# The norm of the differential attention heads: its sum of squares in two fp32r products instead of one fp32 product and four small ones, and at a later place

### What is the reference?

```python
a = p[:, :, 0] - lam * p[:, :, 1]
d_out = einsum('bhqk,bhkd->bhqd', a, v)
...
d_out = rms_norm(d_out, diff_subln) * (1.0 - lambda_init)   # per head, over 128 columns
# rms_norm(x, g) = x * rsqrt(mean(x*x, -1) + 1e-6) * g
d_out = d_out * silu(dg)
...
x = x + einsum('bse,ed->bsd', concatenate([m_out, d_out]), w_out)
```

### Which lines change?

Four steps replace `square_sum`'s five products. `den_spread` no longer fills a tile with the scaled epsilon but writes four diagonal blocks of it, one per block of 128 tokens. VectorE adds this tile to the squares (`diff_sum`); ScalarE rounds the sum to a high part (`diff_high`); VectorE makes the low part (`diff_low`). TensorE then multiplies both by the fp32r matrix of minus ones, and `variance` scales by -1/128. In the instruction lists `square_sum`, `variance` and `first_root` come later in a round.

```diff
-                pe.wait_ge(dsq_ready, c // 2 + 1)
-                pe.wait_ge(rx_ready, c + 1)
-                pe.matmul(ps[:, OUT_BANK, :], ones[:, :], d_sq[:, :], start=True, stop=False, skip_group_check=True)
-                for b in range(TB):
-                    mm = pe.matmul(ps[:, OUT_BANK, b * P:(b + 1) * P], rx_d[:, b, :], ident[:, :], start=False,
-                                   stop=b == TB - 1, skip_group_check=True)
-                mm.then_inc(dss_ready, 1)
+                pe.wait_ge(dlo_ready, c // 2 + 1)
+                pe.matmul(ps[:, OUT_BANK, :], neg_ones[:, :], d_hi[:, :], start=True, stop=False, skip_group_check=True)
+                pe.matmul(ps[:, OUT_BANK, :], neg_ones[:, :], d_lo[:, :], start=False, stop=True, skip_group_check=True
+                          ).then_inc(dss_ready, 1)
...
                 if c + 2 < KC:
-                    square_sum(c)
                     value_half(c + 3, 0)
                     scores2(c + 2, 0)
                     transposes(c + 1, 1)
                     scores2(c + 2, 1)
+                    square_sum(c)
                     value_half(c + 3, 1)
...
-            square_sum(KC - 2)
             pe.wait_ge(g_drained, KC)
             out_chunks(0, 0, KC - 2)
+            square_sum(KC - 2)
             transposes(KC - 1, 1)
...
+            def diff_high(c):
+                act.wait_ge(dsum_ready, c // 2 + 1)
+                if c:
+                    act.wait_ge(d_final, c // 2)
+                act.activation(d_hi[:, :], d_sq[:, :], ACT.Copy).then_inc(dhi_ready, 1)
...
                 high_probs(c + 1, 0)
+                diff_high(c)
                 gate_sigmoid(c + 1)
                 split_unit(g_unit(c + 2))
                 gate_sigmoid(c)
                 exponentials(c + 2, 0)
+                exponentials(c + 2, 1)
                 first_root(c)
-                exponentials(c + 2, 1)
...
-                    dve.tensor_copy(rx_d[:, :, :], r).then_inc(rx_ready, 1)
+                    for b in range(TB):
+                        diag = ts(eps_diag[:, b, :], ident[:, :], den[:, 0, 0, b:b + 1], ALU.mult)
+                    diag.then_inc(rx_ready, 1)
...
+            def diff_sum(c):
+                dve.wait_ge(dsq_ready, c // 2 + 1)
+                dve.wait_ge(rx_ready, c + 1)
+                tt(d_sq[:, :], d_sq[:, :], eps_diag[:, :, :].rearrange("p b f -> p (b f)"), ALU.add).then_inc(dsum_ready, 1)
+            def diff_low(c):
+                dve.wait_ge(dhi_ready, c // 2 + 1)
+                low(d_lo[:, :], d_sq[:, :], d_hi[:, :]).then_inc(dlo_ready, 1)
...
-                ts(d_v[:, :], ps[:, OUT_BANK, :], 1.0 / P, ALU.mult).then_inc(dvar_ready, 1)
+                ts(d_v[:, :], ps[:, OUT_BANK, :], -1.0 / P, ALU.mult).then_inc(dvar_ready, 1)
...
                 den_spread(c + 1)
+                diff_sum(c)
                 slopes(c + 2)
                 value_low(c + 2)
-                variance(c)
                 low_probs(c + 1, 0)
+                diff_low(c)
                 biased(c + 2, 0)
                 biased(c + 2, 1)
+                variance(c)
                 value_drain(c + 3)
                 root(c)
```

More of the change, by code:

```diff
@@ L210, in two_layer_block @@
         d_sq = place("d_sq", [P, T], F32, y_at(4))
+        d_lo = place("d_lo", [P, T], F32R, y_at(4))
         d_y = place("d_y", [P, T], F32, y_at(0))
+        d_hi = place("d_hi", [P, T], F32R, y_at(0))
         bias_h = place("bias_h", [P, T], F32, at["vec"] + 4 * VEC["lambdas"])
@@ L222, in two_layer_block @@
         d_v = put("d_v", [P, T], F32)
-        rx_d = put("rx_d", [P, TB, P], F32)
+        eps_diag = put("eps_diag", [P, TB, P], F32)
         rx_m = put("rx_m", [P, TB, P], F32)
@@ L233, in two_layer_block @@
         rows_t = place("rows_t", [32, T], F32, at["d_v"])
-        rows = place("rows", [P, T], F32R, at["rx_d"])
+        rows = place("rows", [P, T], F32R, at["eps_diag"])
         sq_q = place("sq_q", [P, KC, T], F32, at["pt_hi"])
@@ L300, in two_layer_block @@
             sem("drs_ready"), sem("d_final"), sem("att2_final"), sem("mixed_ready"))
+        dsum_ready, dhi_ready, dlo_ready = sem("dsum_ready"), sem("dhi_ready"), sem("dlo_ready")
         pool_held, gap_zeroed = sem("pool_held"), sem("gap_zeroed")
@@ L1640, in _ @@
             high_probs(KC - 1, 0)
+            diff_high(KC - 2)
             gate_sigmoid(KC - 2)
@@ L2201, in den_spread @@
                 if is_diff(c):
-                    r = den[:, 0, 0, :].rearrange("p (b o) -> p b o", o=1).to_broadcast([P, TB, P])
-                    dve.tensor_copy(rx_d[:, :, :], r).then_inc(rx_ready, 1)
+                    for b in range(TB):
+                        diag = ts(eps_diag[:, b, :], ident[:, :], den[:, 0, 0, b:b + 1], ALU.mult)
+                    diag.then_inc(rx_ready, 1)
                 else:
```

### What did one profiled run look like?

How to read it: one execution, slowest core, us unless ns; L and a number is a source line. 1 busy time by engine, 2 the same in 40 slices (tenths; PEclk the granted TensorE clock), 3 DMA queues, 4 the chain that set the end, 5 groups by cost and what they waited for, 6 DMA issues and landing times.

```text
span 1034.7 us, 13901 instructions
## 1 busy us (share of the span) xinstructions
PE 1021.1 (99%) x5163; PEld 852.9 (82%) x5163; DVE 538.5 (52%) x903; ACT 463.9 (45%) x690; POOL 523.4 (51%) x303
## 2 busy tenths in 40 slices
PE   8999999999999999999999999999999999999998
PEld 7888888788888987888888888889988777877787
DVE  6799785554362775434434311004824176685831
ACT  6222345888753353223323232223454357576540
POOL 4444565933534423444444447446286544665562
PEclk9999999999999999999999999999999999999999
DMA  7233221111142313223222233333132211111112
GB/s 253 83 100 103 82 95 49 60 61 63 61 172 93 123 42 102 99 84 101 101 98 86 100 102 101 103 121 123 41 102 82 82 62 41 61 48 56 41 61 82
DMA packets 26403, 91.12 MB, mean 88 GB/s; under 512 B 3056, under 2 KB 3184, under 8 KB 26224
## 3 DMA queue, kind: packets, MB, share of 16 engines
q1 hardware_dynamic: 26352, 90.42, 26.0%
HBM read 88.31 MB, written 2.10 MB: 87 GB/s over the span
## 4 chain that ended last, share of the span: by engine, by line
PE 84%; DVE 7%; POOL 3%; issue 3%; ACT 2%; DMA 1%; SPq 0%; POOLq 0%; DVEq 0%; ACTq 0%
PE ps L458 25%; PE ps L460 24%; PE ps L459 24%; POOL w_lo L2338 2%; PE ps L918 2%; DVE s L2179 1%; PE ps L942 1%; PE ps L635 1%; DVE resid L1989 1%; POOL sp_lo L2394 1%; PE ps L629 1%; PE ps L615 1%; PE ps L584 1%; PE ps L587 1%; PE ps L593 1%
## 5 line engine op out<-in xcount | busy, mean ns | idle before, releaser
L2338 POOL TENSOR_TENSOR w_lo<-w_raw,w_hi 128x1024 fp32r<-128x1024 f32 x137 | 327.1, 2388 | 401.7 <-ACT w_hi L1121 348.9
L1121 ACT ACTIVATE w_hi<-w_raw 128x1024 fp32r<-128x1024 f32 x133 | 139.1, 1046 | 273.7 <-PE ps L460 273.7
L458 PE MATMUL ps<-a_hi,w_hi 128*128 128x512 f32 (+1 forms) x544 | 211.9, 390 | 1.9 <-POOL w_lo L2441 1.0
L460 PE MATMUL ps<-a_hi,w_lo 128*128 128x512 f32 (+1 forms) x544 | 207.0, 381 | 0.0
L459 PE MATMUL ps<-a_lo,w_hi 128*128 128x512 f32 (+1 forms) x544 | 206.8, 380 | 0.0
L458 PE MATMUL ps<-b_hi,w_hi 128*128 128x512 f32 x392 | 153.1, 390 | 0.8 <-POOL w_lo L2338 0.8
L460 PE MATMUL ps<-b_hi,w_lo 128*128 128x512 f32 x392 | 152.6, 389 | 0.0
L459 PE MATMUL ps<-b_lo,w_hi 128*128 128x512 f32 x392 | 152.5, 389 | 0.0
L458 PEld LDWEIGHTS ps<-a_hi,w_hi 128*128 128x128 f32 x544 | 102.3, 188 | 24.9 <-issue 2.4
L460 PEld LDWEIGHTS ps<-a_hi,w_lo 128*128 128x128 f32 x544 | 102.3, 188 | 20.1
L459 PEld LDWEIGHTS ps<-a_lo,w_hi 128*128 128x128 f32 x544 | 102.4, 188 | 18.7 <-issue 0.5
(11 more groups left out here) (347 smaller groups left out, 1803.1 us busy)
## 6 DMA issues: line engine op xcount, KB each, us to landing
w_raw<-weights SPq DMA_DIRECT2D x156, 512.0 KB, 3.3
resid<-x_t SPq DMA_DIRECT2D x8, 256.0 KB, 6.6
w_raw<-weights SPq DMA_DIRECT2D x8, 256.0 KB, 6.6
resid<-x_t SPq DMA_DIRECT2D x1, 2048.0 KB, 9.2
out_t<-out_sb SPq DMA_DIRECT2D x8, 256.0 KB, 2.0
vec<-vecs SPq DMA_DIRECT2D x1, 220.0 KB, 7.3
vec<-vecs SPq DMA_DIRECT2D x1, 4.0 KB, 1.8
```

The costliest lines, as they stand in the source:

```text
L458: pe.matmul(out, s_hi, m_hi, start=first, stop=False, skip_group_check=True)
L460: return pe.matmul(out, s_lo, m_hi, start=False, stop=last, skip_group_check=True)
L1121: act.activation(w_hi[:, k % 2, 0:width], w_raw[:, k, 0:width], ACT.Copy).then_inc(hi_ready, 1)
L2338: pool.tensor_tensor(w_lo[:, k % 2, 0:width], w_raw[:, k, 0:width], w_hi[:, k % 2, 0:width].bitcast(F32), ALU.subtract).then_inc(lo_ready, 1)
```

### How fast was the old version?

| quantity | before |
|---|---|
| median of 3 runs | 1036.38 us |
| profiled execution: its own time, its span | 1036.86 us, 1034.7 us |
| granted TensorE clock, mean | 1.00 |
| TensorE busy over the span | 1021.1 us (99%) |
| VectorE, ScalarE, GpSimd busy over the span | 538.5, 463.9, 523.4 us |
| window 880 to 920 us: TensorE, VectorE, ScalarE, GpSimd busy | 39.76, 27.87, 25.80, 25.85 us |
| window 960 to 1000 us: TensorE busy | 38.52 us |
| TensorE waits before the transposes (L942) on the joining of the probabilities (L2179), 840 to 1034 us | 1.6 us, 3 times, longest 1.2 |
| ScalarE waits for VectorE before the first two exponentials of the next differential chunk, round 2 | 0.38 and 0.47 us |
| ScalarE, one 128x512 operation; the two of `first_root` | 0.63; 0.62 and 0.63 us |

### What was predicted before the run?

The prediction took TensorE as nearly full, almost level with a VectorE chain releasing it in the first three rounds. From 1036.4 us, minus 1.6 gained in the last round, plus 1.4 lost before: 1036.2 us, range 1032.2 to 1040.0.

### What happened to the run time?

Change in run time: +0.28%.

The changed kernel takes 1039.41 us (median, 1039.09 to 1039.70) against 1036.48 us of the kernel before on the same chip: a ratio of 1.0028, 95% interval 1.0019 to 1.0036. It is slower by 2.9 us, though TensorE has less to do.

A forecast was written before the change was run, and what follows sets the result against it.

The forecast's parts named there:

- its list of what the change adds to VectorE: Each round: VectorE gets an addition and a low part, 0.7 us each; ScalarE separately gets a copy of 0.63 us.
- 1.4 us lost in the first three rounds: Rounds one to three: added work and GpSimd hold ScalarE and VectorE back, 0 to 1 us lost per round.
- 1.6 us gained in the last: Last round: no VectorE chain stands behind, so 1.3 us and a 0.3 us wait for the squares are gained.
- the addition, for which it counted 1.53 us: VectorE's addition, where GpSimd is at work, would stand behind the 1.53 us of GpSimd's next operation.
- The way to a slower kernel that the prediction named: GpSimd holds addition and low part back 2 us a round, ending near 1040 us; slower by over 0.2%: chance 0.27.
- The saving on TensorE: Sum of squares and epsilon, 1.78 us, become two products of about 0.5 us: 1.3 us per round, 5.2 us in all.
- That little of it would arrive: First three rounds: little of TensorE's 5.2 us total saving was expected to shorten the kernel.
- VectorE's chain from the value drain to the transposes: First three rounds: drain, refined root and joining release the transposes; keeps its 11 us, almost level with TensorE.
- the refined root would wait for ScalarE's first root: First three rounds: first root stands behind four more exponentials, so the refined root starts at about the same time.

### Why the kernel became slower, and why the prediction missed it

The main cause is the diagonal of epsilon: VectorE writes it in four small operations right where GpSimd makes the low part of a weight unit. One copy of 0.43 us became four operations that take 3.45 us beside GpSimd (0.88 us in the first round, where GpSimd is all but idle); 2.48 us of it is a single write, the third, that met GpSimd's operation of 2.39 us. They stand ahead of the biased scores in VectorE's list, and TensorE waits for these 1.08 us in the second round, as long in the third and 0.36 us in the last. With these writes alone put into the kernel before it took 1039.75 us, as the whole change does (1039.41), against 1036.77 us of that kernel; with the whole change and the writes moved behind the scores it took 1036.62 us, and with the four made one, which starts before GpSimd does, 1036.72 us: no loss.

Point by point:

- The prediction was 1036.2 us, no change that matters; measured were 1039.41 us, inside its range of 1032.2 to 1040.0 us but near the slow end. The step that failed is its list of what the change adds to VectorE ("an addition and a low part, 0.7 us each"): the diagonal writes were not in it, and no reason is given for counting them as nothing. With these writes alone rounds 2 and 3 grew by 1.20 and 1.23 us and the rest by 0.40 us; with the whole change rounds 2 and 3 grew by 1.30 and 1.33 us. The prediction had 1.4 us lost in the first three rounds and 1.6 us gained in the last; measured were 2.8 us lost and 0.2 us gained.
- It saw that an operation of VectorE can be held beside GpSimd, but looked only at the addition, for which it counted 1.53 us. In the second round the addition took 0.68 us, since it was issued 0.08 us ahead of GpSimd's operation. In the first it took 1.78 us; TensorE waited 0.56 us for the low part of the probabilities behind it, 0.41 us more for the next such part, and 0.57 instead of 0.24 us before the closing transposes: 1.3 us of new waits, as much as was saved, and that round grew by 0.16 us. The way to a slower kernel that the prediction named, the addition and the low part held back by 2 us a round, ends near the measured time, but by luck: in rounds 2 and 3 the addition was not held, the low part took 1.21 us, and with both kept and the diagonal late the loss was gone.
- The saving on TensorE was sized well: predicted 1.3 us in each of four rounds, measured 4.8 us of busy time in all.
- That little of it would arrive was right, but the reason given was wrong. The prediction took VectorE's chain from the value drain to the transposes, 11 us, for a limit of its own, level with TensorE. The drain waits for TensorE (1.32 us in the second round), so the chain starts sooner when TensorE does. With four small products left out of the kernel before and nothing added, the time fell by 3.5 us, in all rounds alike.
- What holds the saving back is the operands that other engines make for TensorE in mid-round. With the sum of squares moved behind them, TensorE reaches the next scores about 1.9 us sooner and waits 1.20 us for the low part of the keys; about 0.4 us of that wait comes from the added sum, which held GpSimd's low parts back. With the diagonal late, each of rounds 2 and 3 has this wait and one of 0.27 us for the biased scores, 1.47 us that the kernel before has not. They take up the 1.3 us saved and leave the 0.16 and 0.18 us by which these rounds are longer (40.83 against 40.67, 41.75 against 41.57 us). When GpSimd made that part earlier, TensorE waited 0.52 and 0.97 us for VectorE in its stead and the rounds stayed as they were (40.81 against 40.83 us). Without the rounding to a high part and the making of the low part, with the diagonal late, the kernel took 1034.69 us against 1036.56 us of the kernel before, where with both it took 1036.62 against 1036.77 us. So these two steps cost 1.7 us of the saving. The wait of 1.20 us for the keys stayed in both. Whether the rest of the saving would arrive without it is not shown: no kernel had the keys earlier and the split left out at once.
- For the first round the prediction said that the refined root would wait for ScalarE's first root instead of for the drain. The trace after shows that wait, 0.94 us, and the refined root starts at 874.64 us instead of 874.55; in the second round the two are level (drain to 916.65, first root to 916.56 us).
- In the last round it expected 1.6 us of gain, since no chain of VectorE stands behind. It was 0.2 us; with the diagonal later 0.63 us. There TensorE waited 0.36 us for the biased scores, behind the diagonal writes once more, and 0.89 us for the low part of the output weights.

On the mechanism: the Trainium skill, "SBUF — State Buffer", section "SBUF: two separate sides", says that VectorE and GpSimd share one pair of ports, that whoever starts first keeps it for the whole instruction, and that the other is blocked meanwhile. It says this of operations of VectorE in a mode that uses both pairs, and of those with two inputs in SBUF beside a GpSimd operation that reads SBUF. The traces agree in the main: the third write, which met GpSimd's 2.39 us, ended 0.09 us after it, and the single operation, with two inputs, that began first, at 894.00, took its plain 0.69 us. They don't agree for the fourth write: it began 0.03 us after GpSimd's next operation (896.61 us, 1.49 us long) and took 0.65 us, so it ended well before that one. Why is open; the page of the profile calls its spans on GpSimd rough.

### What carries over to other kernels?

When one operation of an engine is replaced by several small ones, count each as a chance to be caught behind a neighbour's long operation: look up what GpSimd runs at that very place in every round, not only in the first. Put work that nobody needs soon behind the work that releases the bottleneck engine, or make it one operation; both gave back the whole loss of 2.9 us here. And ask of a chain beside the bottleneck engine what starts it: if that is the bottleneck engine itself, the chain is no reason for a saving to be lost, but the operands that the engine meets sooner are.

### What did the runs show of the hardware?

- Four 128x128 operations of VectorE, SBUF to SBUF, with a scalar for each partition, took 0.87 to 0.88 us with GpSimd idle or nearly so, 2.93 us beside its 128x512 operations on the queries and keys (1.36 and 1.31 us), and 3.45 us beside its 128x1024 operation of 2.39 us, 2.48 us of it in one of the four. The biased scores, which read PSUM and one tile of SBUF, took 0.55 us (128x384) beside that 128x1024 operation (894.14 us in the kernel before) and 0.56 us in the first round, without one.
- The holding goes both ways, by less: GpSimd's low part of the queries took 1.28 us in the first round and 1.75 us in the second, when VectorE's addition had started 0.08 us ahead of it (1.53 us there in the kernel before). Its low part of a weight unit took 2.56 us instead of 2.39 when the single diagonal operation had started 0.41 us ahead.
